# Compressed attention of the prompt in four quarters, and an earlier start of the samples' attention

### Which function is being tuned?

```python
s_c = einsum('bqghd,bcgd->bqghc', qg, k_c) * scale
p_c = softmax(where(valid_c, s_c, NEG)) * valid_c
o_c = einsum('bqghc,bcgd->bqghd', p_c, v_c)
imp = einsum('bqghc,cs->bqgs', p_c, overlap)       # chooses the blocks
...
p_s = softmax(where(valid_k, s_s, NEG))            # chosen blocks
o_s = einsum('bqghn,bgqnd->bqghd', p_s, v_blocks)
p_w = softmax(where(valid_w, s_w, NEG))            # window of 512
o_w = einsum('bqghk,bkgd->bqghd', p_w, v_w)
o = g[..., 0:1] * o_c + g[..., 1:2] * o_s + g[..., 2:3] * o_w
```

### What was edited?

The compressed scores of the prompt are made and worked on in four quarters (query group g, half h of the tiles); the two quarters of the first four tiles are put between the last matmuls of the query part, and TensorE signals the barrier without waiting at it. Their probabilities have a tile of their own. The softmax scale is multiplied into the gain of the queries, so that a maximum is written negated by the reduction, and the later multiplication by the scale is gone. In the loop of 64 steps ScalarE scales the probabilities of the second group, and VectorE those of the first. For the samples the block-diagonal queries lie in two tiles of their own and are made by GpSimd during the prompt's loop; the second sample's key and value pages are loaded in that loop; page numbers are read before the waits that come ahead of the loads; and the first sample's scores are issued before the values of the compressed keys.

```diff
+        def cmp_scores_pe(pe, g, tiles):
+            for t in tiles:
+                for i in range(4):
+                    c0 = 32 * (4 * (t % 4) + i)
+                    mm = pe.matmul(ps[:, CMP_BANKS[g + 2 * (t // 4)], c0:c0 + NC_P],
+                                   q[DH * g:DH * (g + 1), t, i * P:(i + 1) * P], kc_p[DH * g:DH * (g + 1), t // 4, :],
+                                   start=True, stop=True)
+            if t % 4 == 3:
+                mm.then_inc(c_s, 1)
+
+        def cmp_shifted_dve(dve, cv, k):
+            mine, h = pc_valid[:, cmp_half(k), :], cmp_half(k)
+            dve.wait_ge(c_s, k + 1)
+            shown = ps[:, CMP_BANKS[k], :].rearrange("p (n i c) -> p n i c", i=4, c=32)[:, :, :, 0:NC_P]
+            cv.link(dve.tensor_tensor(mine.rearrange("p (n i) c -> p n i c", i=4), shown,
+                                      cmask[:, 0].unsqueeze(1).to_broadcast([P, 4, 4, NC_P]), ALU.add))
+            cv.link(dve.tensor_reduce(c64[:, 0, h], mine, AX_X, ALU.max))
+            dve.tensor_tensor(mine, mine, c64[:, 0, h].unsqueeze(2).to_broadcast([P, 16, NC_P]), ALU.subtract
+                              ).then_inc(c_x, 1)
...
             item_spread_pe(pe, I_Q + 6, 5, 7)
+            pe.wait_ge(att_in, 16 * 8)
+            pe.wait_ge(hq_out, I_Q + 4)
+            pe.wait_ge(rt_ready, 2 * rt_before(N_Q) + 2)
+            cmp_scores_pe(pe, 0, (0, 1))
             gates(1, (0, 1))
             item_rot_pe(pe, I_Q + 6, 5, 7, parts_n)
             item_sums_pe(pe, I_Q + 7, 6)
             gates(1, (2, 3))
             item_spread_pe(pe, I_Q + 7, 5, 7)
+            cmp_scores_pe(pe, 0, (2, 3))
             gates_turned()
+            pe.wait_ge(free[1], F1["nsa"] + 4)
+            cmp_scores_pe(pe, 1, (0, 1))
             pe.wait_ge(gate_ready, 5)
             pe.wait_ge(gate_tabs, 16 * 2)
-            pe.wait_ge(free[1], F1["nsa"] + 4)
             for b in range(SB):
                 mm = pe.matmul(ps[:, 2, 48 * b:48 * b + 48], sel_e[:, b, :], gt[0:ST, 4, :],
                                start=True, stop=True)
-            mm.then_inc(gsel_done, 1)
+            mm.then_inc(gate_turned, 1)
+            cmp_scores_pe(pe, 1, (2, 3))
             item_rot_pe(pe, I_Q + 7, 5, 7, parts_n)
...
+            cv.link(dve.tensor_scalar(gain[:, G_Q:G_Q + 1], gain[:, G_Q:G_Q + 1], SCALE, None, ALU.mult))
             norm_dve(dve, cv, N_Q, 5, xh_n, xl_n, G_NSA)
...
+            cmp_shifted_dve(dve, cv, 0)
...
-            for t in range(KT):
-                for i in range(4):
-                    for g in range(2):
-                        c0 = 32 * (4 * (t % 4) + i)
-                        mm = pe.matmul(ps[:, 4 + 2 * g + t // 4, c0:c0 + NC_P], q[half(g), t, i * P:(i + 1) * P],
-                                       kc_p[half(g), t // 4, :], start=True, stop=True)
-            mm.then_inc(c_s, 1)
+            for g in range(2):
+                cmp_scores_pe(pe, g, (4, 5, 6))
+            pe.wait_ge(hq_out, I_Q + 8)
+            for g in range(2):
+                cmp_scores_pe(pe, g, (7,))
+            pe.wait_ge(c_x, 2)
+            pe.wait_ge(gs_ready, 1)
             scores(0)
             scores(1)
-            pe.wait_ge(c_p, 1)
-            for g in range(2):
-                for t in range(KT):
-                    mm = pe.transpose(ps[:, 4 + 2 * g + t // 4, (t % 4) * P:(t % 4 + 1) * P],
-                                      pc[:, (8 * g + t) * P:(8 * g + t + 1) * P], ident)
-            mm.then_inc(c_t, 1)
-            pe.wait_ge(c_tv, 1)
-            pe.wait_ge(c_ta, 1)
+            for k, bank in enumerate((5, 7, 4, 6)):
+                pe.wait_ge(c_p, k + 1)
+                for t in range(4):
+                    c0 = 32 * (32 * (k % 2) + 16 * (k // 2) + 4 * t)
+                    mm = pe.transpose(ps[:, bank, t * P:(t + 1) * P], pc[:, c0:c0 + P], ident)
+                mm.then_inc(c_t, 1)
+            pe.wait_ge(c_tv, 2)
+            pe.wait_ge(c_ta, 2)
...
+            def scaled(n):
+                t, i, j = part(n)
+                act.wait_ge(a_weight, n + 1)
+                act.wait_ge(a_exp, n + 1)
+                row = pr[:, j, 1, 0:P * (i + 1)]
+                act.activation(row, row, ACT.Copy, scale=ls[:, n % 2, 1:2]).then_inc(a_p2, 1)
...
+            def cmp_exp(k):
+                mine = pc_valid[:, cmp_half(k), :]
+                act.wait_ge(c_x, k + 1)
+                act.activation(mine, mine, ACT.Exp).then_inc(c_e, 1)
+
+            def cmp_taken(h, bank):
+                act.wait_ge(c_t, 2 * h + 2)
+                act.activation(pct[1][:, 4 * h:4 * h + 4, :], ps[:, bank, :].rearrange("p (t c) -> p t c", c=P), ACT.Copy
+                               ).then_inc(c_ta, 1)
+
+            for k in range(4):
+                cmp_exp(k)
             probs(0)
+            cmp_taken(0, 7)
             probs(1)
-            act.wait_ge(c_t, 1)
-            act.activation(pct[1], ps[:, 6:8, :].rearrange("p b (t c) -> p (b t) c", c=P), ACT.Copy
-                           ).then_inc(c_ta, 1)
+            scaled(0)
+            cmp_taken(1, 6)
             for n in range(N_ATT):
                 taken(n)
+                if n + 1 < N_ATT:
+                    scaled(n + 1)
                 if n + 2 < N_ATT:
...
-                cv.link(dve.tensor_reduce(stat[:, j, 0, :], ps[:, 2 * j:2 * j + 2, 0:P * (i + 1)], AX_X, ALU.max))
-                dve.tensor_scalar(stat[:, j, 1, :], stat[:, j, 0, :], -SCALE, None, ALU.mult).then_inc(a_mx, 1)
+                dve.tensor_reduce(stat[:, j, :], ps[:, 2 * j:2 * j + 2, 0:P * (i + 1)], AX_X, ALU.max, negate=True
+                                  ).then_inc(a_mx, 1)
 
             def scaled(n):
 
                 t, i, j = part(n)
                 dve.wait_ge(a_exp, n + 1)
+                past(dve, a_p2, n - 1)
                 cv.link(dve.reciprocal(ls[:, n % 2, :], sums[:, n % 4, :]))
                 gate = gt[:, i, 6 * t + 1 + j:6 * t + 5 + j:3]
-                cv.link(dve.tensor_tensor(ls[:, n % 2, :], ls[:, n % 2, :], gate, ALU.mult))
-                for g in range(2):
-                    row = pr[:, j, g, 0:P * (i + 1)]
-                    ins = dve.tensor_scalar(row, row, ls[:, n % 2, g:g + 1], None, ALU.mult)
-                    if g == 0:
-                        cv.step(ins)
-                    else:
-                        ins.then_inc(a_p, 1)
+                dve.tensor_tensor(ls[:, n % 2, :], ls[:, n % 2, :], gate, ALU.mult).then_inc(a_weight, 1)
+                dve.wait_ge(a_weight, n + 1)
+                row = pr[:, j, 0, 0:P * (i + 1)]
+                dve.tensor_scalar(row, row, ls[:, n % 2, 0:1], None, ALU.mult).then_inc(a_p, 1)
...
-            dve.wait_ge(c_s, 1)
-            dve.wait_ge(pads_set, 2)
-            shown = ps[:, 4:8, :].rearrange("p b (n i c) -> p (b n) i c", i=4, c=32)[:, :, :, 0:NC_P]
-            cv.link(dve.tensor_tensor(pc_valid.rearrange("p (n i) c -> p n i c", i=4), shown,
-                                      cmask[:, 0].unsqueeze(1).to_broadcast([P, 16, 4, NC_P]), ALU.add))
-            cv.link(dve.tensor_reduce(c64[:, 0, :], pc_valid, AX_X, ALU.max))
-            dve.tensor_tensor(pc_valid, pc_valid, over(0), ALU.subtract).then_inc(c_x, 1)
-            maxima(0)
-            maxima(1)
-            dve.wait_ge(c_e, 1)
-            cv.link(dve.tensor_reduce(c64[:, 0, :], pc_valid, AX_X, ALU.add))
-            cv.link(dve.reciprocal(c64[:, 1, :], c64[:, 0, :]))
-            by_tile_ = c64[:, 1, :].rearrange("p (n i) -> p n i", i=4)
-            cv.link(dve.tensor_tensor(by_tile_, by_tile_, cmask[:, 1, :, 0].unsqueeze(1).to_broadcast([P, 16, 4]),
-                                      ALU.mult))
+            def cmp_weighted(k):
+                mine, h = pc_valid[:, cmp_half(k), :], cmp_half(k)
+                dve.wait_ge(c_e, k + 1)
+                cv.link(dve.tensor_reduce(c64[:, 0, h], mine, AX_X, ALU.add))
+                cv.link(dve.reciprocal(c64[:, 1, h], c64[:, 0, h]))
+                cv.link(dve.tensor_tensor(c64[:, 1, h], c64[:, 1, h], c64[:, 2, h], ALU.mult))
+                dve.tensor_tensor(mine, mine, c64[:, 1, h].unsqueeze(2).to_broadcast([P, 16, NC_P]), ALU.mult
+                                  ).then_inc(c_p, 1)
+
+            def cmp_taken(h, bank):
+                dve.wait_ge(c_t, 2 * h + 1)
+                dve.tensor_copy(pct[0][:, 4 * h:4 * h + 4, :], ps[:, bank, :].rearrange("p (t c) -> p t c", c=P)
+                                ).then_inc(c_tv, 1)
+
+            cmp_shifted_dve(dve, cv, 1)
+            dve.wait_ge(gate_ready, 5)
             for g in range(2):
                 gates = gt[:, 0:4, :].rearrange("p i (t g r) -> p t g r i", g=2, r=3)[:, :, g, 0, :]
-                half_ = c64[:, 1, 32 * g:32 * g + 32].rearrange("p (t i) -> p t i", i=4)
-                cv.link(dve.tensor_tensor(half_, half_, gates, ALU.mult))
-            dve.tensor_tensor(pc_valid, pc_valid, over(1), ALU.mult).then_inc(c_p, 1)
```

(166 more changed lines are left out.)

47 lines of the change are left out of this document (20 added, 27 removed).

### Where does the old version spend its time?

One profiled execution on the slowest core, in us unless ns is written; L12 is line 12 of the kernel. 1 busy time (PEld: TensorE's weight loads), 2 busy tenths in 40 slices (PEclk: granted clock), 3 DMA queues, 4 the chain that ended last, 5 costly groups with the idle time before them and its releaser, 6 DMA issues.

```text
span 2862.7 us, 51489 instructions
## 1 busy us (share of the span) xinstructions
PE 2710.4 (95%) x20303; PEld 2491.1 (87%) x20303; DVE 1765.8 (62%) x2923; ACT 1066.5 (37%) x1898; POOL 210.9 (7%) x309
## 2 busy tenths in 40 slices
PE   7999999999999899999999999999978867999999
PEld 7999998787878599999987999999855546999999
DVE  7848753636363588486533684875568843684783
ACT  5525432222222255154314451543235522452451
POOL 0000003212121000000002000000010032000000
PEclk9999999999999999999999999999979988999999
DMA  3232232424242322222327222242140054223222
GB/s 126 84 101 89 87 119 73 142 100 142 99 138 103 113 101 91 87 96 91 122 72 247 89 87 98 89 145 84 60 148 2 1 188 151 89 89 103 82 87 87
DMA packets 84233, 293.70 MB, mean 103 GB/s; under 512 B 10786, under 2 KB 19060, under 8 KB 83010
## 3 DMA queue, kind: packets, MB, share of 16 engines
q1 hardware_dynamic: 64368, 212.40, 22.4%
q0 software_dynamic: 19664, 78.53, 7.9%
HBM read 265.01 MB, written 34.26 MB: 105 GB/s over the span
## 4 chain that ended last, share of the span: by engine, by line
PE 84%; DVE 7%; issue 3%; DMA 3%; ACT 2%; POOL 1%; POOLq 1%; SPq 0%; DVEq 0%; ACTq 0%
PE ps L564 39%; PE ps L688 10%; PE ps L690 10%; PE ps L692 10%; PE ps L1186 4%; DVE att_stats L2319 1%; DVE probs L2331 1%; PE ps L1810 1%; PE ps L1783 1%; PE ps L2221 1%; PE ps L1237 1%; DMA cmp_pages<-in_pages_cmp 1%; DVE w_low L445 1%; DVE probs_T L2341 1%; DMA sample_state<-in_state 1%
## 5 line engine op out<-in xcount | busy, mean ns | idle before, releaser
L445 DVE TENSOR_TENSOR w_low<-w_staged,w_high 128x1024 fp32r<-128x1024 f32 (+1 forms) x182 | 257.3, 1414 | 363.6 <-ACT w_high L440 362.4
L440 ACT ACTIVATE w_high<-w_staged 128x1024 fp32r<-128x1024 f32 (+1 forms) x182 | 212.8, 1169 | 720.3 <-PE ps L564 586.5
L564 PE MATMUL ps<-hh_s,w_high 128*128 128x288 f32 x1408 | 302.1, 295 | 5.6 <-DVE w_low L445 5.6
L564 PE MATMUL ps<-hl_s,w_high 128*128 128x288 f32 x1408 | 299.1, 293 | 0.0
L564 PE MATMUL ps<-hh_s,w_low 128*128 128x288 f32 x1408 | 298.9, 294 | 0.0
L688 PE MATMUL ps<-xh_s,w_high 128*128 128x288 f32 x912 | 270.0, 296 | 1.9 <-issue 1.9
L688 PE MATMUL ps<-t_high,w_high 128*128 128x288 f32 x912 | 268.9, 295 | 0.6 <-DVE w_low L862 0.5
L690 PE MATMUL ps<-xl_s,w_high 128*128 128x288 f32 x912 | 269.2, 295 | 0.0
L690 PE MATMUL ps<-t_low,w_high 128*128 128x288 f32 x912 | 269.1, 295 | 0.0
L692 PE MATMUL ps<-t_high,w_low 128*128 128x288 f32 x912 | 268.6, 294 | 0.0
L692 PE MATMUL ps<-xh_s,w_low 128*128 128x288 f32 x912 | 268.5, 294 | 0.0
(11 more groups left out here) (445 smaller groups left out, 6106.2 us busy)
## 6 DMA issues: line engine op xcount, KB each, us to landing
w_staged<-in_wa SPq DMA_DIRECT2D x190, 512.0 KB, 3.3
w_staged<-in_wb SPq DMA_DIRECT2D x64, 704.0 KB, 4.1
w_next_pair<-in_wa SPq DMA_DIRECT2D x80, 512.0 KB, 3.3
sample_state<-in_state POOLq DMA_DIRECT2D x32, 512.0 KB, 6.9
out_state_s<-sample_state POOLq DMA_DIRECT2D x32, 512.0 KB, 4.6
cmp_pages<-in_pages_cmp POOLq DMA_DIRECT2D x36, 256.0 KB, 4.8
cmp_pages<-in_pages_cmp SPq DMA_DIRECT2D x28, 256.0 KB, 4.6
k_pages<-in_pages_k SPq DMA_DIRECT2D x32, 128.0 KB, 3.2
```

What stands on the lines that cost most here:

```text
L440: act.activation(wh[:, slot, 0:size], wf[:, slot, 0:size], ACT.Copy).then_inc(hi_ready, 1)
L445: dve.tensor_tensor(wl[:, slot, 0:size], wf[:, slot, 0:size], wh[:, slot, 0:size].bitcast(F32), ALU.subtract).then_inc(lo_ready, 1)
L564: mm = pe.matmul(ps[:, out + h, 0:HALF], w[:, slot, cols:cols + P], m[:, h * HALF:(h + 1) * HALF], start=(first and n == 0), stop=(last an ...
```

### What were the times without the change?

| | before |
|---|---|
| median of three runs | 2866.39 us |
| profiled execution | 2864.34 us, span 2862.7 us |
| busy: TensorE, VectorE, ScalarE, GpSimd | 2710.4, 1765.8, 1066.5, 210.9 us |

### What was expected?

The prediction took the kernel as TensorE-bound, with TensorE and VectorE waiting in turn in the attention stage. 13 + 14 + 7.6 + 3 = about 38 us off 2866.4 us gave 2828 us, range 2814 to 2845 us.

### What happened to the run time?

New time over old: 0.9935, so faster.

The changed kernel takes 2847.44 us (median of 4 runs, 2844.69 to 2849.56), the kernel before 2867.09 us in the same session: a ratio of 0.9935, 95% interval 0.9922 to 0.9949. That is 19.6 us less, about half of the 38 us forecast, and 2.4 us above the top of the forecast range of 2814 to 2845 us. The profiled execution took 2847.15 us, span 2845.5 us.

A forecast was written before the change was run, and what follows sets the result against it.

The forecast's parts named there:

- The entry: Compressed attention of the prompt: quarters save 17 us behind the query part, scores placed there cost about 4 us; 13 us won.
- the price of the scores: In the query stage: compressed scores, 13.89 us for all on TensorE, half ahead of the barrier, cost about 4 us there.
- The loop of 64 steps: Prompt loop: TensorE, 159 us busy, becomes the bound; about 14 of 21.9 us of waits are won, the rest goes to handoffs.
- ScalarE as the risk: Prompt loop: ScalarE's 28 us of scaling fall between exponentials and transposes; with scores added in full, 2873 us; slower: chance 0.02.
- the step from "VectorE is less busy" to "the wait goes": Prompt loop: VectorE loses half of 43.2 us and all of 10.5 us, so about 14 us of TensorE's waits go.
- the forecast's main lever: Prompt loop: half of VectorE's 43.2 us of scaling moves to ScalarE, as about 64 copies of 437 ns, 28 us.
- The samples: Samples' attention: 3.6 us of wait and 4 us by overlapped first scores at the start, 3 us in the batch loop.
- the wait of 3.6 us for the block-diagonal queries: Start of the samples: these queries no longer stand between the stages, so TensorE's wait of 3.6 us goes.

### Why was the prediction right in direction, and the gain half of the forecast?

The main cause of the measured outcome: the kernel became 19.6 us faster because the attention's start no longer waits for one softmax in one piece (TensorE's waits in this entry fell from 18.2 to 6.5 us), the loop of 64 steps waits less for scaled probabilities (21.9 to 15.6 us), and the samples' attention got 12.2 us shorter. The forecast was 38 us. Two things kept back some 18 us of it. The change issues the compressed scores of one query group after the other's instead of in turn. And VectorE's low part of each head tile's output holds up the next maximum; it stood there before as well, but the change made its wait longer. With the scores in turn again the kernel took 2838.04 us, with the low part one step later 2836.4 us, and with both 2829.02 us, against 2847.44 us as changed and 2828 us forecast.

**The entry (end of the query part and the prompt's compressed attention), forecast 13 us, won 3.8 us.** The prediction had the part behind the query matmuls shorter by 17 us and the query part longer by 4 us, for the scores placed there, priced from 13.89 us for all 128 matmuls. Measured, the query part, to the end of its last matmuls, became 8.3 us longer (22.4 to 30.7 us) and the part behind it 12.1 us shorter (35.3 to 23.2 us). The wait of 12.8 us did go: 4.9 us in three pieces remain. The step that failed is the price of the scores. It took 13.89 us as a property of the matmuls, and it was one of their order. Of these matmuls with 64 rows, two on different halves of the rows ran over each other: in turn they start in pairs, 6 to 7 ns apart, and 128 took 13.89 us; in one half, one starts every 213 ns. The last 64 took 7.04 us in turn and 10.50 us one group after the other, all at a granted clock of 0.50. With the scores in turn the query part is 3.8 us longer than before, as forecast, and the rest 15.3 us shorter. The kernel before with only this order changed took 10.3 us more, its scores 26.0 us. The diff shows it: the loop over the groups moved from innermost to outermost. The Trainium skill, page "TensorEngine Tiling (Array Packing)", section "Tiling Modes", says that "Different tiles can execute LdWeights and Matmul in parallel", and it lists two tiles of 64 rows. The trace agrees, by the paired starts and by 7.04 against 10.50 us. In turn, the matmuls also write two banks of PSUM; a change of bank within one half brought no overlap, and no run here has both halves in one bank.

**The clock of the entry.** TensorE's clock fell to half (from 2.4 to 1.2 GHz) in this part in both kernels: at 2072.1 us in the kernel before, after waits of 0.87 and 1.43 us, and at 2074.1 us in the changed kernel, after one of 0.86 us. What made it fall no run shows. Windows of 5 us of the changed kernel:

```profile
2075.00:2080.00 5.00, 5.00 (x33) 5.00 (x33) 2.77 (x4) 1.04 (x5) 0.00 (x0) 0.50 0.32 105
...
2090.00:2095.00 5.00, 5.00 (x30) 5.00 (x30) 2.45 (x7) 0.86 (x2) 1.43 (x3) 0.50 0.69 249
...
2110.00:2115.00 5.00, 5.00 (x26) 2.38 (x24) 2.88 (x10) 2.63 (x11) 0.00 (x0) 0.50 1.31 426
2115.00:2120.00 5.00, 5.00 (x28) 2.39 (x26) 2.51 (x6) 2.76 (x10) 0.00 (x0) 0.65 0.47 142
...
2140.00:2145.00 5.00, 5.00 (x32) 2.25 (x32) 2.95 (x9) 3.18 (x9) 0.00 (x0) 0.76 0.01 3
...
2270.00:2275.00 5.00, 3.67 (x18) 1.55 (x14) 3.53 (x11) 3.04 (x10) 1.71 (x4) 0.71 0.48 136
```

The second column is the length, the third TensorE's busy time, the number ahead of the last two the clock. TensorE is busy all of the windows at 2075 and 2090 and still at half clock. The prediction put no price on this. In the kernel before the clock was back at 1.00 from 2109.7 us, 1.6 us ahead of the loop's first scores; here from 2118.5 us, 9.1 us behind them.

**The loop of 64 steps, forecast 14 us, won 2.1 us.** The prediction said that TensorE would become the bound once VectorE was relieved, and that 14 of 21.9 us of waits would go. It named ScalarE as the risk. The waits fell only to 15.6 us, and the period of one head tile (eight steps) from 22.80 to 21.91 us, some 7 us over eight tiles; about 4 us went back in TensorE's own busy time (160.6 to 164.8 us), from the half clock at the start and two dips at 2140 and 2270 us. The step that failed is the one from "VectorE is less busy" to "the wait goes". 10.4 us of the waits, though put down to ScalarE's scaling, came from VectorE's order. When a head tile is finished, ScalarE writes the high part of its output and VectorE takes the rest as the low part. At each of these boundaries VectorE stood idle about 1.5 us for the high part, wrote the low part, and only then took the maximum on which the rest hangs. It waited for this seven times, 10.8 us in all, against 4.1 us in the kernel before: the moved scaling stands ahead of the high part in ScalarE's order.

```profile
engine line waited for: us in total, times, longest us
...
DVE al L2407 <- ACT ah L2349: 10.8, 7, 1.5
...
PE ps L2267 <- ACT probs L2345: 10.4, 8, 1.3
```

The low part one step later, with the same work on each engine, took the loop to 168.4 us, the 14 us forecast: 12.7 us of waits (21.9 to 9.2 us) and 1.6 us of busy time. ScalarE's load was not the limit: with it unchanged at 126 us the waits for ScalarE fell to 1.0 us. The risk that the prediction named was real in another form, through ScalarE's order and not its load. And the moved scaling, the forecast's main lever, was worth nothing in the changed kernel: with the scaling back on VectorE alone, the period was 21.82 us, and VectorE's seven waits for the high part took 4.0 us. It is worth 0.8 us per head tile once the low part is later (20.84 against 21.65 us).

**The samples, forecast 7.6 us at their start and 3 us in their loop, won 12.2 us.** By place this was nearly right: from the prompt's last values to the first sample's transposes it took 35.4 us before and 27.3 us after, 8.1 us less, and from there to the output projection 4.1 us less. By cause it was in part luck. The prediction counted waits and overlap alone, and said that the wait of 3.6 us for the block-diagonal queries would go; 1.6 us of it remain. Of the 12.2 us, 5.2 us are time in which TensorE stood idle (41.7 to 36.5 us), and 7.0 us are its busy time (75.4 to 68.4 us) for the same matmuls, at a granted clock of 0.90 against 0.82. Timeline of TensorE in the changed kernel:

```profile
2301.23 1.95 PE L2521 MATMUL ps<-overlap,x_normed 63*128 63x14 f32 x16 [0.29 <-DVE x_normed L2623]
2303.11 1.94 PE L2491 MATMUL ps<-k_pages,q_of_batch 128*64 128x512 f32 x8
...
2306.07 1.10 PE L2527 MATMUL ps<-vc_sample,squares 63*32 63x64 f32 x64
```

The first sample's scores follow the block sums at once, and the values of the compressed keys come behind them. The first pages' scores took 1.94 us where they had taken 3.68 us: the clock was at 1.00 there, against 0.50 from 2311.0 to 2317.9 us before. The forecast did not have this part. No run took the samples' parts one by one.

The three stretches, from one execution of each kernel, give 18.1 us; the rest of the 19.6 us between the medians is within what executions differ by.

### What carries over to other kernels?

Where a diff splits or moves a run of matmuls that use part of the rows, look which index is innermost: two row halves in turn took 7.04 us for 64 matmuls, one half after the other 10.50 us, so the order is part of the price that a line of the profile shows. Where work is moved off a busy engine, follow its queue past the operation that moves: an operation that waits for another engine (here 1.5 us for the high part) can hold up the next maximum, and then relief elsewhere is worth nothing until it is put later. Ask too what stands behind the moved work in the order of the engine that takes it. A wait put down to one engine can have its cause two steps back; the idle time ahead of that engine's own instruction says so.

### What did the runs show of the hardware that I had not expected?

Matmuls of 64 rows and 31 columns at half clock: 0.109 us each in turn on the two row halves (128 in 13.89 us), 0.21 us each on one half after the other in the kernel before (125 in 26.04 us), though a single one lasts 398 ns in both. In turn they start in pairs, 6 to 7 ns apart; on one half one starts every 213 ns. The profile's busy time does not tell the two apart, since both show TensorE as fully busy.

Matmuls on different row halves did not start in the order of the program where one run of them met the next. In the kernel before with one group after the other, a first matmul of the prompt's scores (rows 0 to 63) starts at 2107.70 us, and three compressed scores that stand ahead of it in the program (rows 64 to 127) start at 2107.90 us and behind.

TensorE at 100% busy did not get its clock back: from 2075 to 2100 us of the changed kernel it was busy 24.9 of 25 us at a granted clock of 0.50. It came back at 2118.5 us, some 9 us into the loop.
